# Odd chunks of the activations through ScalarE's DMA queue

## The edit

The four odd chunks of x are issued by ScalarE, between `vec` and `table`. SyncE issues the first weight quarters and the even chunks, in turn. Semaphores, tiles and the arithmetic are as before.

```diff
@@ -412,10 +412,10 @@
                   .then_inc(first_loaded[q] if q < 3 else w_loaded[0], 16)
 
             load_first(0)
-            for k in range(KC):
+            for k in range(0, KC, 2):
                 sp.dma_start(x_all[:, k, :], A["x"][k * P:(k + 1) * P, :]).then_inc(x_in[k], 16)
-                if k < 3:
-                    load_first(k + 1)
+                if k < 6:
+                    load_first(k // 2 + 1)
             for n in range(1, RAW):
                 load_pair(n)
             sp.dma_start(u_s[:, :, 0:HIST], A["hist"]).then_inc(hist_in, 16)
@@ -1009,6 +1009,8 @@
                     high_part(ORDER[SPLIT[s]])
 
             act.dma_start(vec[:, :], A["vec"]).then_inc(vec_in, 16)
+            for k in range(1, KC, 2):
+                act.dma_start(x_all[:, k, :], A["x"][k * P:(k + 1) * P, :]).then_inc(x_in[k], 16)
             act.dma_start(table[:, :], A["table"]).then_inc(tab_in, 16)
             act.wait_ge(pool_set, 5)
```

## The program it belongs to

```python
def mixer_inputs(h, w_in):
    N, T, _ = h.shape
    q, k, v, a, g = jnp.split(h @ w_in, [ATT_WIDTH, 2 * ATT_WIDTH, 3 * ATT_WIDTH,
                                         3 * ATT_WIDTH + CONV_WIDTH], axis=-1)
...
q, k, v, u = mixer_inputs(rmsnorm(xp, norm_mix_g[l]), w_in[l])
att = dilated_attention_prompt(q, k, v, rpb_table)
...
xp = xp + mixer_outputs(att, u_full, conv_w[l], conv_b[l], conv_ln_g[l], conv_ln_b[l], w_out[l])
...
xp = xp + cross_attend(rmsnorm(xp, norm_x_g[l]), mk, mv, w_xq[l], w_xo[l])
xp = xp + swiglu(rmsnorm(xp, norm_ffn_g[l]), w_ffn_gate[l], w_ffn_up[l], w_ffn_down[l])
```

## The kernel as it stood

| what | value |
|---|---|
| median of 3 runs | 451.15 us (449.56 to 453.6) |
| profiled execution, its own time | 449.8 us |
| span of its slowest core (core 2) | 448.0 us |
| spans of all cores | 434.4 to 448.0 us |
| TensorE matmuls busy | 405.6 us, 91% of the span |
| VectorE, ScalarE, GpSimd busy | 42%, 29%, 33% |
| DMA over the span | 102.13 MB, mean 228 GB/s |

### Profiler output for the unedited kernel

One profiled execution on the slowest core, in us unless ns is written; L12 is line 12 of the kernel. 1 busy time (PEld: TensorE's weight loads), 2 busy tenths in 40 slices (PEclk: granted clock), 3 DMA queues, 4 the chain that ended last, 5 costly groups with the idle time before them and its releaser, 6 DMA issues.

```text
span 448.0 us, 8014 instructions; the slowest of 8 cores (434.4 to 448.0 us)
## 1 busy us (share of the span) xinstructions
PE 405.6 (91%) x3177; PEld 384.8 (86%) x3177; DVE 188.0 (42%) x513; ACT 130.0 (29%) x255; POOL 145.7 (33%) x202
## 2 busy tenths in 40 slices
PE   1998889779999999889998948999999999999994
PEld 1897889669998998679798948889999999999994
DVE  1789513822969784940212503531333333320002
ACT  3943213111434443546415201631300000010000
POOL 5934272628264647726334300004200000001121
PEclk9999999897999999989999989999999999999998
DMA  7976999999979693385479987944887878877601
GB/s 151 339 224 142 240 273 224 225 193 223 177 284 237 178 210 117 116 339 180 153 243 304 303 302 220 346 187 147 270 288 285 287 279 292 283 285 281 241 1 50
DMA packets 21597, 102.13 MB, mean 228 GB/s; under 512 B 4668, under 2 KB 7448, under 8 KB 13132
## 3 DMA queue, kind: packets, MB, share of 16 engines
q1 hardware_dynamic: 18000, 85.71, 57.9%
q0 software_dynamic: 3392, 15.85, 16.3%
q10 hardware_dynamic: 168, 0.06, 0.1%
HBM read 91.90 MB, written 14.45 MB: 237 GB/s over the span
## 4 chain that ended last, share of the span: by engine, by line
PE 65%; DMA 19%; POOL 6%; DVE 4%; issue 3%; ACT 2%; DVEq 0%; ACTq 0%; SPq 0%; POOLq 0%
PE bank L696 26%; PE bank L680 22%; DMA raw<-w_dram 12%; PE bank L988 9%; DMA ks_T<-ks_dram 3%; DVE yc L1380 2%; DMA strip<-o_scratch_dram 2%; DMA o_scratch_dram<-o_tab 2%; PE bank L774 1%; PE bank L755 1%; DMA table<-table_dram 1%; POOL bias L592 1%; PE bank L859 1%; PE bank L763 1%; POOL g_tab L528 1%
## 5 line engine op out<-in xcount | busy, mean ns | idle before, releaser
L696 PE MATMUL bank<-xn,raw 128*128 128x136 f32 x832 | 98.6, 281 | 5.7 <-DMA raw<-w_dram 5.7
L696 PEld LDWEIGHTS bank<-xn,raw 128*128 128x128 f32 x832 | 98.1, 192 | 5.9 <-DMA raw<-w_dram 5.9
L680 PE MATMUL bank<-h,w_hi 128*128 128x356 f32 (+1 forms) x384 | 81.4, 330 | 4.7 <-POOL w_lo L377 2.5
L642 POOL TENSOR_SCALAR xn<-xT,vec 128x136 f32<-128x136 f32 x24 | 18.1, 755 | 193.6 <-DVEq L1492 193.5
L680 PEld LDWEIGHTS bank<-h,w_hi 128*128 128x128 f32 x384 | 65.8, 193 | 7.1 <-DVE w_lo L377 2.9
L377 POOL TENSOR_TENSOR w_lo<-raw,w_hi 128x1024 fp32r<-128x1024 f32 x18 | 43.2, 2400 | 70.1 <-ACT w_hi L1004 70.0
L680 PE MATMUL bank<-m_part,w_hi 128*128 128x256 f32 x256 | 48.3, 289 | 4.0 <-issue 1.7
L1004 ACT ACTIVATE w_hi<-raw 128x1024 fp32r<-128x1024 f32 x30 | 31.4, 1053 | 69.5 <-DMA raw<-w_dram 43.0
L680 PE MATMUL bank<-h,w_lo 128*128 128x356 f32 (+1 forms) x192 | 49.2, 324 | 0.0
L680 PEld LDWEIGHTS bank<-m_part,w_hi 128*128 128x128 f32 x256 | 40.1, 193 | 5.6 <-issue 2.5
L696 PE MATMUL bank<-mixT,raw 128*128 128x136 f32 x352 | 41.7, 279 | 0.9 <-issue 0.9
(11 more groups left out here) (200 smaller groups left out, 494.3 us busy)
## 6 DMA issues: line engine op xcount, KB each, us to landing
raw<-w_dram SPq DMA_DIRECT2D x63, 1024.0 KB, 6.1
ks_T<-ks_dram POOLq DMA_DIRECT2D x5, 768.0 KB, 15.5
out_ks_dram<-ks_T SPq DMA_DIRECT2D x5, 768.0 KB, 20.8
vs<-vs_dram POOLq DMA_DIRECT2D x1, 3840.0 KB, 16.8
out_vcs_dram<-vs SPq DMA_DIRECT2D x1, 3840.0 KB, 20.4
strip<-e_scratch_dram POOLq DMA_DIRECT2D x12, 256.0 KB, 8.4
x_all<-x_dram SPq DMA_DIRECT2D x8, 356.0 KB, 8.9
out_ck_dram<-ck_dram SPq DMA_DIRECT2D x3, 768.0 KB
```

Source lines behind the costliest of these rows:

```text
L642: pool.tensor_scalar(xn2[:, k, :], xT[:, k, :], vec[:, gain + k:gain + k + 1], None, ALU.mult)\
L680: last = pe.matmul(out[:, 0:cn], wt[i][:, w], rhs[:, kc, part, c0:c0 + cn], start=kc == 0 and m == 0, stop=kc == KC - 1 and m == 2)
L696: last = pe.matmul(out[:, 0:OT], w[:, kc * P:(kc + 1) * P], rhs[:, kc, 0:OT], start=kc == 0, stop=kc == KC - 1)
```

## Expected

The prediction took the change to act only in the first 16 us, where TensorE waits for data. It summed 451.15 + 1.0 (later start less gain) + 0.3 (table) = 452.5 us, range 449 to 456.

## Measured

Slower: a run takes 1.8% more time than it did.

The changed kernel took 459.47 us (median, 457.33 to 465.25) against 452.38 us for the kernel before in the runs beside it; the ratio is 1.0184, 95% interval 1.013 to 1.0237: slower by 1.84%. The ratio leaves out slow executions, such as that of 465.25 us, in which two cores had a granted clock of 0.91 and 0.92 against 0.96 or more in the other three, so it is not the quotient of the two medians. The profiled execution took 457.33 us, its slowest core (core 2 again) 455.5 us.

The account below looks back on a forecast made before the run.

Parts of the forecast that it names:

- The start of TensorE: First matmul, at 9.21 us before: claimed to start 1 to 2 us later, at about 10.3 if ScalarE's sixth issue sticks.
- The two delays: Before the first matmul: ScalarE held by six issues to about 5.9 us, and chunk 0 landing some 1.5 us later; claimed to overlap.
- The 1.5 us put on chunk 0: First transfers: chunk 0 lands some 1.5 us later, after 1.2 MB rather than 0.6 MB have moved, if sharing is even.
- 0.8 us at most: After TensorE's first matmul: gaps of 0.58 us and a smaller one, so earlier odd chunks win about 0.8 us at most.
- The sum: Whole kernel: 451.15 us plus 1.0 for the start less the gain, plus 0.3 for the table, gives 452.5 us.
- The even sharing: First transfers: odd chunks travel beside the first weights and chunk 0, sharing evenly; chunk 0 some 1.5 us later.
- about +1 us in all: TensorE's early part: start 1 to 2 us later, minus the 0.8 us won by earlier odd chunks.
- The table: Behind four chunks on ScalarE: lands 6 to 8 us later, nearly all absorbed by GpSimd's idle time; 0.3 us added.
- the 7.57 us of idle time: GpSimd idle before its first low part at 54.80 us: claimed to absorb nearly all of the table's delay.
- The strongest slowdown named: Table over 10 us later, GpSimd's 7.57 us run out by 3, start 3 us late: 457 us; slower by over 1%, chance 0.12.

## Review

### Why the prediction was wrong

The main cause: with a queue of their own, the odd chunks of x land ahead of weight quarters that ScalarE must take before it may go on. The last quarter landed at 20.0 us instead of 13.7 (mean of eight cores), and the first matmul stage ended about 7 us late: the 251st matmul started at 59.4 us instead of 52.2, the 401st at 83.1 instead of 76.0. On the slowest core the late stage also freed a weight buffer 6.8 us late; the load into it landed 10.8 us late, TensorE stood idle for 9.16 us instead of 3.23, and the core ended 7.5 us late (455.5 us instead of 448.0). That this is near the 7 us of the first stage is partly chance: over the eight cores the lateness fell to 4.3 us at the 601st matmul and was 6.3 us at the end. With one queue, as before the change, and the transfers merely issued in the order in which they had landed after it, the kernel took 459.45 us, 1.0153 of the kernel before: the order is enough, without a second queue, a late table or issues on ScalarE.

- **The start of TensorE was forecast 1 to 2 us later; right.** The mean of the cores went from 8.9 to 9.9 us, and the slowest core's, forecast at about 10.3, from 9.21 to 10.51. ScalarE was indeed held by its issues, to 5.58 us; it then waited a further 0.84 us for chunk 0, which shared the DMA engines with chunk 1 (landed at 8.3 and 8.5 us on the slowest core). The two delays overlapped, as was said. The 1.5 us put on chunk 0 is less than its own figures give (0.6 MB more at the cited 118 to 320 GB/s is 1.9 us or more); it landed 1.0 us later, 7.7 instead of 6.7, so here the size came out by luck.
- **That the odd chunks, once TensorE had started, could only win, 0.8 us at most, because it runs dense soon after: this is the step that failed.** The sum had no term for the weight quarters behind the first; their delay was put at nothing without a reason. The even sharing was applied to the first quarter and chunk 0 and to nothing behind them. The same sharing delays every later quarter on SyncE's queue, here by more the further back it stands: quarters 1, 2 and 3 landed at 11.9, 16.2 and 20.0 us instead of 9.7, 11.8 and 13.7. ScalarE takes quarters and chunks in a fixed order, so chunks that had long landed waited behind a quarter that had not. What the sum had as about +1 us in all was about +7 at the end of the first stage: the lateness is 1.0 us at the 1st matmul, 3.0 at the 25th, 5.8 at the 49th and 7.3 at the 149th. Part of the last rise is a wait for VectorE's sum of squares (2.62 us on the slowest core), which comes behind the late chunks.
- **The table was forecast 6 to 8 us later and absorbed by GpSimd's idle time, with 0.3 us left; the outcome held, the reason did not.** On the slowest core GpSimd began at 17.27 us instead of 6.33, 10.9 us later. It still had 2.16 us to spare at its first low part, but only because that part's own input had moved from 54.80 to 59.56 us. Nor do the 7.57 us of idle time that it rested on stand for the other cores: before the change six of the eight had 1.5 to 2.6 us ahead of that low part, and after it three had none. TensorE's mean wait for the low part stayed at 0.9 us all the same, as the first stage was late too; with the table as late and the quarters issued ahead of the even chunks it was 2.2. With everything else on time, a table issued behind all eight chunks (GpSimd began at 21.05 us, later than after the change) made the kernel take 1.0170 of the time before (460.14 us), and TensorE waited 5.46 us for GpSimd on the slowest core, where it had waited 2.48.
- **The sum of 452.5 us with 456 at the upper end took one term too small and missed that there were two.** They overlap instead of adding. In the changed kernel, issuing the table ahead of the odd chunks alone left 1.0170 of the time before, the quarters ahead of the even chunks alone 1.0152 (1.0065 to 1.0239); both together 1.0040 (0.9996 to 1.0083). What remains, and a third wait that shows behind these two, are not explained. The strongest slowdown named, 457 us from a table that exhausts GpSimd's slack and a start 3 us late, came near the time by luck: on the slowest core the slack was not exhausted, and the start was 1.3 us late.

The Trainium skill, page "DMA: Bandwidth & Descriptors", section "Issuing engines are not separate DMA queues", says that transfers issued by different engines run on the same 16 DMA engines and interleave, and that issuing from several saves issue time only. The traces agree on the rate: the last of the twelve first transfers landed at 21.6 us in the changed kernel and at 19.8 to 22.2 in the other four with two queues, against 19.4 to 22.4 in the three with one, so a second queue brought none. But the time to issue was not all that changed here: the order of arrival changed too. The same page, section "Queues, rings and completion order", has each DMA engine take turns between the queues. In the changed kernel that is about what shows: by 16.8 us ScalarE's four chunks (1,424 KB) had landed, and of SyncE's three quarters and two chunks (1,480 KB). With the quarters on ScalarE's queue instead it was not even: by 9.7 us 1,068 KB had landed from SyncE's queue and 256 KB from ScalarE's.

### What to carry to other kernels

A second DMA queue changes the order of arrival, not only who issues: list the transfers that a consumer takes in a fixed order, and work out for each one, not only the first, how many bytes now travel beside it. Keep what is needed first, and small transfers at the head of long chains, ahead of bulk on either queue. Where an engine's slack covers a delay, ask whether it does so on every core, and still does once the other delay is taken away: two overlapping costs each look harmless, or useless to mend, when tried alone.

### What was not expected of the hardware

The two queues do not always share evenly. With the quarters on ScalarE's queue, three chunks of 356 KB had landed from SyncE's by 9.7 us, and one quarter of 256 KB from the other, at 8.3. Why was not tried.

A small store can take very long to land. In the run with table and quarters ahead, whose profiled execution (460.95 us) was longer than its median, a 64 KB store of `v_nat` on core 5 (the chain, then the timeline of TensorE) took 30 us to land and held ScalarE's next write of that buffer, and TensorE with it:

```profile
98.96 30.32 DMA out_v_dram<-v_nat
```

```profile
130.00 2.86 PE L756 MATMUL bank<-kT,qT 64*128 64x512 f32 x6 [8.88 <-ACT v_nat L1060]
```

All eight cores of that execution have this wait (3.2 us or more). The changed kernel has it on three cores (2.9 to 4.2 us), none of them its slowest; in the profiled execution of the kernel before it is 1.3 us at most. Why the store takes so long was not tried.
